# VectorE's order around the split of weights in an encoder block with 16,384 experts

### What does this kernel compute?

```python
def peer(u, w_q, sub_keys, expert_u, expert_v):      # u = rmsnorm(h), 528 tokens of 2048
    ...                                              # top 16 of 16,384 experts for each token and head
    gates = jax.nn.softmax(top.astype(jnp.float32), axis=-1)
    z = jnp.einsum('thed,td->the', expert_u[eidx], tb)
    act = (gates * jax.nn.gelu(z.astype(jnp.float32))).astype(tb.dtype)
    return jnp.einsum('the,thed->td', act, expert_v[eidx])
```

### What does the change do?

In the z loop the first dot product of a block is taken between the scaling of z and the subtraction for the low half of the weights; the others stay behind it. In the output loop the products of z and gates are taken ahead of that subtraction, and their own low halves stay behind it.

```diff
-            def z_scale(n, u, stored):
+            def z_scale(n, u, stored, between=()):
 
                 dve.wait_ge(w_used, n + (Z1 + 3))
                 if stored is not None:
                     dve.wait_ge(z_st[u], stored)
                 dve.tensor_tensor(zs[u][:, :], bk[u][:, 0:NT], rsB[:, 0:NT], ALU.mult).then_inc(z_out, 1)
+                for p in between:
+                    dot(p)
                 lo(n + (Z1 + 2), u)
...
-                z_scale(n, n % 2, 8 * (n - n % 2))
-                for p in dots(n):
+                z_scale(n, n % 2, 8 * (n - n % 2), dots(n)[0:1])
+                for p in dots(n)[1:]:
                     dot(p)
...
+                    for jj in NEXT_TILES[r] if more else []:
+                        product(g + 1, 1 - par, jj)
                     if not (tail and r >= 6):
                         lo(O1 + n + 2, r % 2)
                     for jj in NEXT_TILES[r] if more else []:
-                        product(g + 1, 1 - par, jj)
                         product_lo(1 - par, jj, 8 * g + 88)
```

### Where does the old version spend its time?

How to read it: one execution, slowest core, us unless ns; L and a number is a source line. 1 busy time by engine, 2 the same in 40 slices (tenths; PEclk the granted TensorE clock), 3 DMA queues, 4 the chain that set the end, 5 groups by cost and what they waited for, 6 DMA issues and landing times.

```text
span 4470.4 us, 65628 instructions
## 1 busy us (share of the span) xinstructions
PE 4313.6 (96%) x24970; PEld 3936.6 (88%) x24970; DVE 3437.8 (77%) x4121; ACT 1292.2 (29%) x1230; POOL 978.0 (22%) x821
## 2 busy tenths in 40 slices
PE   8999999999999999999988999999999999999998
PEld 5788878898989788887788999999999998999998
DVE  5767675888888644547888888887876878888886
ACT  4223222212222331222223444323233222222223
POOL 0111101010100200010112222345541222333233
PEclk9999999999999999999999999999999999999999
DMA  6988986889899978899536888899997888998985
GB/s 215 314 289 290 310 289 216 295 287 289 284 289 290 322 249 269 285 305 351 188 129 222 305 324 320 345 368 375 368 365 296 336 317 317 351 353 324 351 335 189
DMA packets 397518, 1331.93 MB, mean 298 GB/s; under 512 B 29680, under 2 KB 203776, under 8 KB 281712
## 3 DMA queue, kind: packets, MB, share of 16 engines
q1 hardware_dynamic: 333808, 934.49, 60.4%
q0 software_dynamic: 63616, 396.32, 23.3%
HBM read 1133.37 MB, written 331.42 MB: 328 GB/s over the span
## 4 chain that ended last, share of the span: by engine, by line
PE 66%; DVE 16%; DMA 7%; issue 6%; ACT 3%; SPq 1%; POOL 1%; DVEq 0%; ACTq 0%; POOLq 0%
PE bank L798 21%; PE bank L800 20%; PE bank L799 20%; DVE w_lo L1510 5%; DMA w_raw<-v_blocks 4%; DVE v_sums L2085 3%; ACT w_hi L1117 2%; DMA u_rows<-u_turned_c 2%; DVE out_sums L2108 1%; DVE u_row L2030 1%; DVE hot_j L2040 1%; PE bank L898 1%; PE bank L905 1%; ACT x_hi_o L1421 1%; PE bank L1032 1%
## 5 line engine op out<-in xcount | busy, mean ns | idle before, releaser
L798 PE MATMUL bank<-x_hi,w_hi 128*128 128x352 f32 (+2 forms) x5760 | 1947.5, 338 | 35.8 <-DVE w_lo L1510 26.6
L799 PE MATMUL bank<-x_lo,w_hi 128*128 128x352 f32 (+2 forms) x5760 | 1935.9, 336 | 0.0
L800 PE MATMUL bank<-x_hi,w_lo 128*128 128x352 f32 (+2 forms) x5760 | 1933.3, 336 | 0.0
L1117 ACT ACTIVATE w_hi<-w_raw 128x2048 fp32r<-128x2048 f32 x432 | 826.6, 1913 | 1669.4 <-PE bank L800 1581.9
L1510 DVE TENSOR_TENSOR w_lo<-w_raw,w_hi 128x2048 fp32r<-128x2048 f32 x432 | 994.2, 2301 | 373.1 <-ACT w_hi L1117 371.1
L798 PEld LDWEIGHTS bank<-x_hi,w_hi 128*128 128x128 f32 x5760 | 1088.0, 189 | 140.6 <-issue 44.5
L799 PEld LDWEIGHTS bank<-x_lo,w_hi 128*128 128x128 f32 x5760 | 1088.0, 189 | 84.8 <-issue 2.6
L800 PEld LDWEIGHTS bank<-x_hi,w_lo 128*128 128x128 f32 x5760 | 1088.8, 189 | 82.4
L798 PE MATMUL bank<-x_hi_o,w_hi 128*128 128x352 f32 x2048 | 672.1, 328 | 42.3 <-DVE w_lo L1510 30.5
L800 PE MATMUL bank<-x_hi_o,w_lo 128*128 128x352 f32 x2048 | 666.9, 326 | 0.0
L799 PE MATMUL bank<-x_lo_o,w_hi 128*128 128x352 f32 x2048 | 665.2, 325 | 0.0
(11 more groups left out here) (310 smaller groups left out, 2932.7 us busy)
## 6 DMA issues: line engine op xcount, KB each, us to landing
v_rows<-v_blocks SPq DMA_DIRECT2D x128, 1024.0 KB, 10.7
w_raw<-u_blocks SPq DMA_DIRECT2D x128, 1024.0 KB, 6.5
w_raw<-v_blocks SPq DMA_DIRECT2D x128, 1024.0 KB, 6.4
w_raw<-w_proj SPq DMA_DIRECT2D x112, 1024.0 KB, 7.3
u_raw_a<-u_blocks SPq DMA_DIRECT2D x99, 1024.0 KB, 8.4
u_rows<-u_turned_a SPq DMA_DIRECT2D x396, 256.0 KB, 5.7
z_scratch<-z_stage POOLq DMA_DIRECT2D x128, 176.0 KB, 5.4
g_scratch<-g_chunk SPq DMA_DIRECT2D x11, 2048.0 KB, 13.3
```

Of the source, the lines that this page charges most:

```text
L798: pe.matmul(dst, whi, xhi, start=start, stop=False)
L799: pe.matmul(dst, whi, xlo, start=False, stop=False)
L800: return pe.matmul(dst, wlo, xhi, start=False, stop=stop)
L1117: act.activation(WH[s][:, :], RAW[s][:, :], ACT.Copy).then_inc(w_hi, 1)
```

### What were the times without the change?

| what | value |
|---|---|
| median of three runs | 4474.6 us |
| profiled execution: its time / its span | 4471.9 us / 4470.4 us |
| granted TensorE clock, mean | 0.987 |
| busy: PE / DVE / ACT / POOL | 96% / 77% / 29% / 22% |
| 3330 to 4430 us: PE waits for `w_lo` of VectorE | 35.5 us, 18 times, longest 5.0 |
| 3330 to 4430 us: ScalarE's `w_hi` waits for the load of v blocks | 74.1 us, 14 times |
| landing of one 1 MB weight load, median | 6.4 us |

### What was predicted before the run?

The prediction took TensorE to bound the kernel, waiting for VectorE in two of the three stretches touched. 4474.6 us less 22 (z blocks with one-hots) and 43 (output blocks) gave about 4410 us, 4380 to 4445 in 8 of 10 cases.

### Did it help?

Faster: a run takes 1.3% less time than it did.

The changed kernel takes 4413.2 us (median of four runs, 4409.0 to 4425.0) against 4473.2 us before: a ratio of 0.9871, interval 0.985 to 0.9892, some 58 us less. Its profiled execution is the slowest of the four, 4425.0 us with a span of 4423.5, so the sums over its trace come to 47 us less and not to 58 or 60.

A forecast was written before the change was run, and what follows sets the result against it.

The forecast's parts named there:

- The z blocks with one-hots: Z blocks with one-hots: a dot product in VectorE's 1.42 us gap brings one-hots forward; 22 of TensorE's 26.6 us wait gained.
- The other z blocks: Z blocks without one-hots: TensorE is busy all of the time, so no gain.
- The output blocks: Output blocks: products first cover VectorE's 0.56 us gaps; 4.8 us lost in each of 15 groups, 72 us, taken as 43.
- The strongest way to end slower: Late z blocks: later subtractions delay weight loads, TensorE waits 0.8 us in some 60 blocks; about 4485 us; chance of slower 0.05.
- The terms given for it: Slower case: 22 us gained in one-hot blocks, 20 in output blocks, against 0.8 us waits in some 60 late z blocks.

### Why was the prediction right?

The forecast was 4410 us from 4474.6, and 4413.2 us was measured. The main cause: VectorE ran its instructions in their program order and stood idle at waits for ScalarE while work lay ready behind the wait, in stretches where TensorE was waiting for VectorE. Filling that idle time shortened them. Moving the dot product in the blocks with one-hots alone gave 28 us, moving the products in the output blocks alone 25 us, both 50 us, all of the change 58 to 60 us. Only part of the filled time came off the end: in front of the low halves of the products VectorE had idled for 68 us, and the output blocks became 25 to 34 us shorter.

The Trainium skill says in "TensorE: Matmul & The Clock Gate", section "Architectural detail: the array is 16× 32×32, not 1× 128×128", that ScalarE's and VectorE's queues are strictly first in, first out. The traces agree: gaps of 1.42 and 0.56 us stayed open with ready work behind them, and closed when the program's order changed.

- **The z blocks with one-hots, forecast 22 us less, measured 29 in the trace and 28 by the clock.** The forecast put a dot product into VectorE's 1.42 us gap ahead of the split (the subtraction for the low half of the weights), so that the one-hots come earlier. The mechanism was as told; the dot takes 2.2 us. The size came from the row of TensorE's waits, 26.6 us. The forecast took 22 of it. Blocks with two dot products took 11.4 to 11.5 us where those with one took 9.5, so 2 us in 19 intervals, 38 us. They take 9.9 to 10.0 now, which is 1.5 us in each, the 1.42 us of the gap. The length of the blocks, and the gap in each long one, was the better row to count from: 19 times 1.42 is 27 us.
- **The other z blocks, forecast no change, measured 12 us more in the one trace.** The forecast had TensorE busy all the time there. In that trace, of the slowest run of the changed kernel, this step missed. About 5 us of it is one stall: VectorE waited 10 us for a store of z, then the dot product ahead of the split waited 1.8 us for its gathered row and held the split back, and TensorE waited 8.7 us instead of the 2.5 to 3.9 of kernels that have the split first. The Trainium skill says in "DMA: Bandwidth & Descriptors", section "Issuing engines are not separate DMA queues", that DMAs of all issuers interleave on the same 16 engines. The trace fits that: GpSimd issued loads of 2.9 MB for the first output group at 2854 us, and right behind them ScalarE stood idle for 5.8 us for a weight load of SyncE, and VectorE for the store and the gathered row. The other 7 us are a matmul pace of 162 ns instead of 160, which came with either order and isn't the change's doing as far as the runs show. With the old order in these blocks alone the time was 4419.3 us, not lower than 4413.2, so the 5 us are not confirmed by the clock.
- **The output blocks, forecast 43 us less, measured 34 in the trace and 25 by the clock when changed alone.** The forecast: VectorE, late by its gaps, makes TensorE wait for the next group's low halves, its granted clock falls for a while, and both end when the products go first. These waits, 10.9 us in seven places, did go; after three of them the clock had fallen to its lower level. In all TensorE's idle time there fell from 51.8 to 33.2 us, and the same matmuls took 985.7 us instead of 1001.2, at a granted clock of 0.98 instead of 0.97. Two more kernels bear out that the filled gap is what counts: with the low halves' gap filled by an addition and the products as late as before, the kernel took 4409.5 us; with the products early and the gap open, 4438.2. Neither is a pure test. In the first TensorE also waited 18 us less behind late loads than in the changed kernel, for a reason that was not tried, and in the second the split stands behind the open gap and is later too.
- **The size of that term.** It was 9 us too large by the trace and 18 by the clock: the forecast counted all of the 4.8 us that a group lost as VectorE's and gave 2.9 of them back, on account of a DMA share of 0.91 to 0.96; 2.2 came (66.2 to 64.0). About 2 us a group were never VectorE's. TensorE waited 29.5 us behind late weight loads in the output blocks before the change and 28.6 after it. Without the 2.9 MB of loads for a later group, which come in a burst once a group, a group took 61.3 us, its matmuls' bare time, and the kernel 4376.2 us. So the limit that was left is the one the forecast named, DMA, but it was there before as well.
- **The strongest way to end slower,** late weight loads in about 60 late z blocks, did not come. The split is later in each of them, and a load lands late in two. The terms given for it, 22 and 20 us less and 48 more, add up to 4481 and not to 4485.

That the sum landed within 4 us of the measured time is partly luck. In the trace the terms come to 47 us less where 65 were forecast: 7 more than forecast in one, 9 less in another, and 16 us of cost that was not forecast (12 in the late z blocks, 4 ahead of all of them). By the clock the two parts together, without the late z blocks, gave 50 us.

### What carries over to other kernels?

Where an engine waits in its program's order for another's result, look for an instruction behind that wait which is ready, and put it ahead; which one matters little, as an addition in the gap did as well as the products. Choose one whose own inputs are surely there: a dot product on a gathered row is free in the gap until its gather is late, and then it holds back what the busiest engine needs (seen once, in one trace). Size the gain from the lengths of repeated blocks, not from the sum of the waits alone, and sort the waits of the busiest engine by what stands at their end: the 29 us behind late loads did not go with a better order on VectorE, and a mean DMA share (0.87 over these blocks) does not show the burst that causes them.

### What did the runs show of the hardware that was not expected?

TensorE had two paces at a granted clock of 1.00 without any idle time. In the late z blocks (z blocks behind those with one-hots), 48 matmuls of 352 columns took 7.68 us in three of the eight traces (the kernel before, the one with only the products moved, and the one with the low halves ahead of the split) and 7.79 us in the other five; 1252 and 1235 matmuls in 200 us. It is no gap at a block's end. At the faster pace the starts of matmuls lie 157 to 164 ns apart, 160 on average; at the slower one the distances go from 155 to 169 ns in a pattern that comes again every 12 matmuls, 162 on average. The kernel before has both: 7.79 us a block ahead of the one-hots, 7.68 behind them. Over 63 blocks it is 7 us. The order of VectorE in those blocks doesn't set it, since kernels with the same order there had either pace; what does was not tried.
